# Hybrid mixer layer on eight cores: where x and the attention scores are transposed, and where squares are summed

**Trace summary.** How to read it: one execution, slowest core, us unless ns; L and a number is a source line. 1 busy time by engine, 2 the same in 40 slices (tenths; PEclk the granted TensorE clock), 3 DMA queues, 4 the chain that set the end, 5 groups by cost and what they waited for, 6 DMA issues and landing times.

```text
span 1325.7 us, 18198 instructions; the slowest of 8 cores (1299.7 to 1325.7 us)
## 1 busy us (share of the span) xinstructions
PE 1239.0 (93%) x6480; PEld 590.0 (45%) x6480; DVE 472.8 (36%) x764; ACT 481.7 (36%) x882; POOL 109.5 (8%) x121
## 2 busy tenths in 40 slices
PE   6688289999999999999998999999989999999995
PEld 3233134444444445555554444444434444444442
DVE  4255333232222343244452222222222453443433
ACT  4264242222222433222224555555542222222221
POOL 1000000000000000000000000000002222222221
PEclk9898799999999999999999999999989999999998
DMA  8979995303001494445264000216780182433321
GB/s 195 211 185 214 122 115 127 83 17 84 21 17 41 131 166 89 87 105 106 58 122 99 17 17 16 49 35 122 172 267 0 44 341 93 165 128 121 112 79 64
DMA packets 61114, 140.47 MB, mean 106 GB/s; under 512 B 32961, under 2 KB 45377, under 8 KB 47313
## 3 DMA queue, kind: packets, MB, share of 16 engines
q1 hardware_dynamic: 53394, 88.45, 22.6%
q0 software_dynamic: 7632, 50.86, 22.2%
HBM read 153.39 MB, written 29.36 MB: 138 GB/s over the span
## 4 chain that ended last, share of the span: by engine, by line
PE 84%; DMA 9%; ACT 2%; DVE 2%; SPq 1%; issue 1%; POOL 0%; DVEq 0%; ACTq 0%; POOLq 0%
PE ps L276 83%; DMA mem_pages<-x 6%; DMA mem_pages<-w_pages 2%; DMA mem_pages<-mem_pages 1%; DVE mem_pages L388 1%; PE ps L279 1%; ACT mem_pages L384 1%; SPq L410 1%; PE ps L644 1%; ACT mem_pages L499 0%; ACT mem_pages L497 0%; ACT mem_pages L638 0%; POOL mem_pages L291 0%; DVE mem_pages L980 0%; ACT stat L253 0%
## 5 line engine op out<-in xcount | busy, mean ns | idle before, releaser
L276 PE MATMUL ps<-mem_pages 128*128 128x512 bf16 (+2 forms) x5760 | 1211.2, 371 | 54.6 <-DMA mem_pages<-mem_pages 29.5
L276 PEld LDWEIGHTS ps<-mem_pages 128*128 128x128 bf16 x5760 | 554.8, 98 | 670.3 <-issue 76.4
L634 ACT ACTIVATE mem_pages<-mem_pages,small_c 128x512 bf16<-128x512 f32 x96 | 68.8, 716 | 289.7 <-DVE mem_pages L692 156.8
L1029 DVE SCALAR_TENSOR_TENSOR mem_pages<-ps,stat,mem_pages 128x512 f32<-128x512 f32 x128 | 96.0, 750 | 165.0 <-PE ps L276 153.5
L1034 ACT ACTIVATE jk<-mem_pages 128x512 bf16<-128x512 f32 x64 | 40.3, 630 | 224.3 <-DVE mem_pages L1029 224.3
L1037 POOL TENSOR_TENSOR mem_pages<-mem_pages 128x512 f32<-128x512 f32 x64 | 81.1, 1267 | 273.0 <-ACT jk L1034 273.0
L291 POOL DMA_DIRECT2D mem_pages<-w_pages x52 | 27.6, 538 | 823.1 <-PE ps L276 195.6
L814 DVE TENSOR_TENSOR mem_pages<-mem_pages 128x526 f32<-128x526 f32 (+3 forms) x80 | 56.0, 700 | 80.6 <-ACT mem_pages L808 75.6
L681 DVE TENSOR_TENSOR mem_pages<-ps,mem_pages 128x512 f32<-128x512 f32 x32 | 22.1, 692 | 159.2 <-PE ps L276 159.2
L667 DVE CAST mem_pages<-ps 128x512 bf16<-128x512 f32 (+1 forms) x24 | 14.5, 603 | 158.9 <-PE ps L276 158.9
L384 ACT ACTIVATE mem_pages<-mem_pages 128x2048 bf16<-128x2048 f32 (+1 forms) x19 | 36.2, 1904 | 75.7 <-DMA mem_pages<-x 75.7
(11 more groups left out here) (56 smaller groups left out, 410.5 us busy)
## 6 DMA issues: line engine op xcount, KB each, us to landing
mem_pages<-w_pages POOLq DMA_DIRECT2D x44, 1024.0 KB, 11.0
mem_pages<-x SPq DMA_DIRECT2D x32, 1024.0 KB, 7.2
out<-mem_pages SPq DMA_DIRECT2D x15, 1024.0 KB, 4.7
y_scr<-mem_pages SPq DMA_DIRECT2D x96, 128.0 KB, 2.2
mem_pages<-y_scr SPq DMA_DIRECT2D x12, 1024.0 KB, 10.5
mem_pages<-w_pages POOLq DMA_DIRECT2D x8, 512.0 KB, 17.7
mem_pages<-mem SPq DMA_DIRECT2D x2, 1024.0 KB, 9.9
mem_pages<-mem_norm SPq DMA_DIRECT2D x1, 1024.0 KB
```

The costliest lines, as they stand in the source:

```text
L276: return lambda e: e.matmul(out, lhsT=lhsT, rhs=rhs, start=start, stop=stop)
L634: P.op("act", lambda e: e.activation(out=yv, in_=tmp, func=AF.Copy, scale=gbr[:, c:c + 1]), reads=[tmp_b[i], gbr_b], writes=[ring_b[r]])
L1029: P.op("dve", lambda e, br=br: e.scalar_tensor_tensor(out=ov, in0=psb(bks[br]), scalar=sc(rc + br * 16), in1=ov, op0=ALU.mult, op1=ALU.add ...
```

**Starting point.**

| | before |
|---|---|
| time, median of 3 runs | 1326.15 us (1324.95 to 1326.52) |
| the profiled execution | 1327.29 us, span of its slowest core 1325.7 us |
| spans of the 8 cores | 1299.7 to 1325.7 us |
| TensorE, matmuls (PE) | 1239.0 us busy, 93% |
| VectorE, ScalarE, GpSimd | 472.8, 481.7, 109.5 us busy |
| chain that ended last | TensorE 84%, DMA 9%, ScalarE 2%, VectorE 2% |
| DMA | 140.47 MB, 61114 packets, of which 32961 under 512 B |

**Task.**

```python
def pool_mixer(xa, w_pool, scale):
    B, S, _ = xa.shape
    xg = xa.reshape(B, S, POOL_GROUPS, POOL_GROUP_DIM).astype(jnp.float32)
    csum = jnp.cumsum(xg, axis=1)                        # inclusive prefix sums
    t = jnp.arange(1, S + 1, dtype=jnp.float32)          # number of positions seen
    outs = []
    for g, w in enumerate(POOL_WINDOWS):
        cg = csum[:, :, g]                               # (B, S, Cg)
        lower = jnp.pad(cg[:, :S - w], ((0, 0), (w, 0), (0, 0)))  # csum[t - w], 0 if t < w
        count = jnp.minimum(t, float(w))[None, :, None]
        outs.append((cg - lower) / count - xg[:, :, g])
    d = jnp.stack(outs, axis=2).astype(xa.dtype)         # (B, S, G, Cg)
    y = jnp.einsum('bsgc,gcd->bsgd', d, w_pool)
    return y.reshape(B, S, POOL_WIDTH) * scale

def spatial_gating(u, v, ln_g, ln_b, w_s, b_s):
    B, S, _ = v.shape
    n_chunks = S // SGU_CHUNK
    vn = layernorm(v, ln_g, ln_b)
    vc = vn.reshape(B, n_chunks, SGU_CHUNK, SGU_HEADS, SGU_HEAD_DIM)
    causal = jnp.tril(jnp.ones((SGU_CHUNK, SGU_CHUNK), dtype=bool))
    w = jnp.where(causal[None], w_s, jnp.zeros_like(w_s))      # (H, T, T)
    z = jnp.einsum('hts,bnshd->bnthd', w, vc) + jnp.transpose(b_s)[None, None, :, :, None]
    return u * z.reshape(B, S, SGU_WIDTH)

def memory_cross_attention(q, k, v):
    B, S, _ = q.shape
    M = k.shape[1]
    qh = q.reshape(B, S, XATTN_HEADS, XATTN_HEAD_DIM)
    kh = k.reshape(B, M, XATTN_HEADS, XATTN_HEAD_DIM)
    vh = v.reshape(B, M, XATTN_HEADS, XATTN_HEAD_DIM)
    s = jnp.einsum('bshd,bmhd->bhsm', qh, kh).astype(jnp.float32) * (1.0 / math.sqrt(XATTN_HEAD_DIM))
    p = jax.nn.softmax(s, axis=-1).astype(vh.dtype)
    o = jnp.einsum('bhsm,bmhd->bshd', p, vh)
    return o.reshape(B, S, XATTN_WIDTH)

def reference(x, mem, norm_pre, w_in, pool_w, pool_scale, sgu_ln_g, sgu_ln_b, sgu_w, sgu_b,
              mem_norm, w_kv, branch_norm, w_out, norm_post):
    mem_n = rmsnorm(mem, mem_norm)                        # (B, M, D), shared by all layers
    for l in range(DEPTH):
        h = rmsnorm(x, norm_pre[l])                       # (B, S, D)
        proj = jnp.einsum('bsd,de->bse', h, w_in[l])      # (B, S, IN_WIDTH)
        xa, ga, u, vb, gb, q, gc = split_cols(proj, IN_SPLITS)
        k_m, v_m = split_cols(jnp.einsum('bmd,de->bme', mem_n, w_kv[l]), (XATTN_WIDTH, XATTN_WIDTH))

        ya = pool_mixer(xa, pool_w[l], pool_scale[l]) * jax.nn.silu(ga)
        yb = spatial_gating(u, vb, sgu_ln_g[l], sgu_ln_b[l], sgu_w[l], sgu_b[l]) * jax.nn.silu(gb)
        yc = memory_cross_attention(q, k_m, v_m) * jax.nn.silu(gc)

        g_a, g_b, g_c = split_cols(branch_norm[l], BRANCH_WIDTHS)
        y = jnp.concatenate([rmsnorm(ya, g_a), rmsnorm(yb, g_b), rmsnorm(yc, g_c)], axis=-1)
        out = jnp.einsum('bse,ed->bsd', y, w_out[l])
        x = x + rmsnorm(out, norm_post[l])
    return x

```

**Change tried.** TensorE transposes all 16 tiles of x in the v stage, a tile ahead of its matmuls; only the 16 rows of the halo still go by DMA. The order of the first four tiles is new, and x loads 5 to 7 are issued earlier. In `finish_y` ScalarE writes the squares in float32, GpSimd adds those of the eight channel groups of a branch, and one set of four one-column matmuls per branch and 512 tokens takes the sum over channels. mem is loaded, normalized and transposed during the gating stage instead of the pooling stage. In the attention stage the normalized scores are transposed by DMA, and the softmax is made two blocks ahead. The first unit of the output projection is put in front of the last part of the last attention block. Weight pages are requested at somewhat other points.

```diff
-    def xs_view(i):
-        return vb(gain["xs_p"] * PG_B + (i % 2) * 4096, 2048)
+    def xs_slot(i):
+        if i in gain["extra"]:
+            return gain["extra"][i]
+        return vb(gain["xs_p"] * PG_B + (i % 2) * 4096, 2048), gain["xs_b"][i % 2]
...
+        sqo, sqb = (gain["junk"][0], gain["junk"][1]) if i in gain["early"] else (xs, xsb)
+        P.op("act", lambda e: e.activation(out=sqo, in_=xt, func=AF.Square, scale=D ** -0.5, accum_out=c),
+             reads=[xb], writes=[sqb, stb])
...
     W2, W3, W4 = wbuf(("v", 0, 1)), wbuf(("v", 1, 0)), wbuf(("v", 1, 1))
     x_a(0)
     x_a(1)
+    x_a(2)
     x_pe(0)
-    x_a(2)
+    x_a(3)
     x_pe(1)
-    x_a(3)
+    x_load(4, [W2[1].wtok])
+    x_load(5, [W4[0].wtok])
+    x_load(6, [W4[1].wtok])
+    x_load(7)
+    v_mm(0, 0, 0, 0)
+    v_mm(1, 0, 0, 0)
     x_pe(2)
-    x_load(4, [W2[1].wtok])
-    for tt in range(3):
-        v_mm(tt, 0, 0, 0)
+    v_mm(2, 0, 0, 0)
     x_pe(3)
     v_mm(3, 0, 0, 0)
     for tt in range(4):
         v_mm(tt, 0, 0, 1)
-    x_load(5, [W3[1].wtok])
     x_a(4)
-    x_dma(4)
-    x_load(6, [W4[1].wtok])
+    for part in range(2):
+        for tt in range(4):
+            v_mm(tt, 0, 1, part)
+    drop(*VN, dyn=False)
+    take(*VN)
+    vn_b += [nbuf("vn%d" % tt, VN[tt // 4]) for tt in range(NTT)]
+    for kh, part in ((0, 0), (0, 1), (1, 0), (1, 1)):
+        for tt in range(3):
+            v_mm(tt, 1, kh, part)
+            if (kh, part) == (1, 1):
+                v_ln(tt)
+    x_pe(4, (7, 7))
     x_a(5)
-    x_dma(5)
-    x_load(7)
-    for hf, kh in ((0, 1), (1, 0)):
-        for part in range(2):
-            for tt in range(4):
-                v_mm(tt, hf, kh, part)
-    for tt in range(4):
-        v_mm(tt, 1, 1, 0)
-    for tt in range(4):
-        v_mm(tt, 1, 1, 1)
-        v_ln(tt)
+    v_mm(3, 1, 0)
+    v_mm(3, 1, 1)
+    v_ln(3)
...
     for tt in range(4, NTT):
         v_mm(tt, 0, 0)
         v_mm(tt, 0, 1)
+        if tt + 1 < NTT:
+            x_pe(tt + 1)
         if tt + 2 <= NTT:
             x_a(tt + 2)
-            x_dma(tt + 2)
+        if tt + 2 == NTT:
+            x_dma(NTT)
         v_mm(tt, 1, 0)
...
+            pump(1, cap=8)
         if tt == 5:
             sgu_load()
         if tt == 7:
             sgu_mask()
-            pump(1)
+            pump(2)
...
-    sq_b = [stg_buf("sq%d" % i, 12288 + i * 1024, 1024) for i in range(3)]
+    sq_b = [stg_buf("sq%d" % i, 12288 + i * 2048, 2048) for i in range(2)]
+    acc_p = dyn()
+    acc_v = [vf(acc_p * PG_B + t * 2048, 512) for t in range(4)]
+    acc_b = [nbuf("acc%d" % t, acc_p) for t in range(4)]
...
         ystore.setdefault((tb, br), []).append(tok)
-        P.op("act", lambda e: e.activation(out=sq, in_=tmp, func=AF.Square), reads=[tmp_b[i]], writes=[sq_b[i]])
+        first = ch == 0
+        dst, dst_b = (acc_v[tb], acc_b[tb]) if first else (sq_v[rr["sq"] % 2], sq_b[rr["sq"] % 2])
+        P.op("act", lambda e: e.activation(out=dst, in_=tmp, func=AF.Square), reads=[tmp_b[i]], writes=[dst_b])
+        if first:
+            return
+        rr["sq"] += 1
+        last = ch == 7
+        acc = acc_v[tb]
+        accl_v, accl_b = accl_s[tb % 2]
+        P.op("pool", lambda e: e.tensor_tensor(out=accl_v if last else acc, in0=acc, in1=dst, op=ALU.add),
+             reads=[dst_b, acc_b[tb]], writes=[accl_b if last else acc_b[tb]])
+        if not last:
+            return
...
+                                                            skip_group_check=True))
+            P.group("pe", fns, reads=[accl_b], writes=[ssb])
+        pend.append((ss_group, rr["pj"] + 2))
...
     def proj(key, col0, tb, b):
+        if len(pend) and pend[0][1] <= rr["pj"]:
+            pend.pop(0)[0]()
+        rr["pj"] += 1
...
+    xm_p = dyn()
+    xt_p[0] = xt_p[1] = xm_p
+    xt_b[0] = xt_b[1] = nbuf("xm", xm_p)
+    gain["p"] = dyn()
...
+    memn_b = [[nbuf("memn%d" % m, memn_p)] for m in range(2)]
+    nt_load(0, mem_d[0:128])
+    dma_sp(page_f(gain["p"]), mem_norm_d.partition_broadcast(128), writes=[gain["b"]], sem="d_g")
...
+    A0 = VN[0]
     for h in range(8):
         for tb in range(NTB):
             b_block(h, tb)
+            if (h, tb) == (1, 0):
+                mem_a(0)
+                nt_load(1, mem_d[128:256])
+            if (h, tb) == (1, 2):
+                mem_b(0)
+            if (h, tb) == (2, 0):
+                mem_a(1)
+            if (h, tb) == (2, 2):
+                mem_b(1)
+                drop(xm_p, gain["p"], gain["xs_p"])
             if h == 7:
                 drop(VN[tb], dyn=False)
+                if tb == 0:
+                    take(A0)
+                    poolw_b = nbuf("poolw", A0)
+                    dma_pool(vb(A0 * PG_B, 2048), pool_w_d, writes=[poolw_b], sem="d_m2")
         if h % 2 == 1:
             wdone(("u", h // 2), ("gb", h // 2))
-        pump(keep=1, cap=6 if h < 5 else 5)
+        pump(cap=6 if h > 1 else 4)
...
-            if g == 0 and tb < 2:
-                mem_a(tb)
-            if g == 0 and tb == 2:
-                mem_b(0)
-                mem_b(1)
-                drop(xm_p[0], xm_p[1], gain["p"], gain["xs_p"])
...
+            P.op("dve", lambda e, q=q: e.tensor_scalar(out=spn_v[n % 2][:, q * 256:(q + 1) * 256], in0=sp_v[q],
+                                                       scalar1=sc(ST_RI + k4 + q), scalar2=None, op0=ALU.mult),
+                 reads=[C0["p_b"][q], kb], writes=[C0["pn_b"][n % 2][q]])
         bfree(bp, bp + 1)
+        P.op("sp", lambda e: e.dma_start_transpose(out=pt_v[n % 2].rearrange("p (k t) -> p k t", k=8),
+                                                   in_=spn_v[n % 2]),
+             reads=C0["pn_b"][n % 2], writes=[C0["pt_b"][n % 2]], dma_sem="d_pt%d" % (n % 2))
...
-        bt = balloc()
-        ptv = psb_bf(bt).rearrange("p (m t) -> p m t", m=2)
-        for q in range(4):
-            fns = [tr(ptv[:, mc, q * 128:(q + 1) * 128], spn_v[q][:, mc * 128:(mc + 1) * 128])
-                   for mc in range(2)]
-            P.group("pe", fns, reads=[C0["pn_b"][q], id_b], writes=[bank[bt]])
-        P.op("act", lambda e: e.copy(out=pt_v.rearrange("p m t -> p (m t)"), in_=psb_bf(bt)),
-             reads=[bank[bt]], writes=[C0["pt_b"]])
         cst[n]["sis"] = [silu_of(bg) for bg in bgs]
-        bfree(bt, *bgs)
+        bfree(*bgs)
...
-            fns = [mm(psb(bo), vmem[:, mc, c0:c0 + 128], pt_v[:, mc, :], mc == 0, mc == 1) for mc in range(2)]
-            P.group("pe", fns, reads=[C0["pt_b"], kv_b], writes=[bank[bo]])
+            ptm = pt_v[n % 2].rearrange("p (q m t) -> p m q t", q=4, m=2)
+            fns = [mm(psb(bo).rearrange("p (q t) -> p q t", q=4), vmem[:, mc, c0:c0 + 128], ptm[:, mc], mc == 0,
+                      mc == 1) for mc in range(2)]
+            P.group("pe", fns, reads=[C0["pt_b"][n % 2], kv_b], writes=[bank[bo]])
...
+    c_1a(1)
+    c_1a_copy(1)
+    c_1b(1)
...
-        if n + 1 < len(blocks):
-            c_1a(n + 1)
-            c_1a_copy(n + 1)
+        if n + 1 == len(blocks):
+            gp["p"] = dyn()
+            gp["b"] = nbuf("gpost", gp["p"])
+            dma_sp(page_f(gp["p"]), norm_post_d.partition_broadcast(128), writes=[gp["b"]], sem="d_g")
+            flush_ss()
+            take_orow(0)
+            wo_unit(0, 0)
+        if n + 2 < len(blocks):
+            c_1a(n + 2)
+            c_1a_copy(n + 2)
         c_3(n)
-        if n + 1 < len(blocks):
-            c_1b(n + 1)
+        if n + 2 < len(blocks):
+            c_1b(n + 2)
+        if tb == 1:
+            wdone(("q", hh))
         if tb == 3:
-            wdone(("q", hh), ("gc", hh))
+            wdone(("gc", hh))
...
             if tb == 2:
                 wo_load(2)
...
+            if db == 0 and tt == 0:
+                continue
             if db == 0:
                 take_orow(tt)
             wo_unit(tt, db)
+            if db == 0 and tt == 1:
+                flush_ss()
+                for tb in range(1, 4):
+                    branch_rstd(tb)
```

More of the change, by code:

```diff
@@ L186, in build_program @@
     small = sb("small_c", [128, 112], F32)
+    accl = sb("accl", [128, 1024], BF16)
+    accl_s = [(accl[:, i * 512:(i + 1) * 512], Buf("accl%d" % i)) for i in range(2)]
     jk = sb("jk", [128, 512], BF16)
@@ L392, in nt_pe @@
     def nt_pe(i, dests, dest_bufs, banks):
-        xsb, xs = gain["xs_b"][i % 2], xs_view(i)
+        xs, xsb = xs_slot(i)
         for half in range(2):
@@ L408, in nt_dma @@
     def nt_dma(i, out, dest_bufs, np=128):
-        xs = xs_view(i)[0:np]
-        P.op("sp", lambda e: e.dma_start_transpose(out=out, in_=xs), reads=[gain["xs_b"][i % 2]],
+        xs, xsb = xs_slot(i)
+        xs = xs[0:np]
+        P.op("sp", lambda e: e.dma_start_transpose(out=out, in_=xs), reads=[xsb],
              writes=dest_bufs, dma_sem="d_tr%d" % (i % 2))
@@ L417, in build_program @@
     gain["xs_b"] = [nbuf("xs0", PS1), nbuf("xs1", PS1)]
+    gain["extra"] = {i: (vb(VN[2] * PG_B + (i % 2) * 4096, 2048), nbuf("xse%d" % i, VN[2])) for i in (2, 3)}
```

(56 more changed lines are left out.)

19 lines of the change are left out of this document (5 added, 14 removed).

**Effect.** The kernel now needs 0.63% less time.

| | before | after |
|---|---|---|
| time, median | 1326.15 us | 1317.74 us |
| ratio, 95% interval | | 0.9937 [0.9915, 0.9959] |
| profiled execution, span of its slowest core | 1327.29, 1325.7 us | 1316.7, 1315.2 us |
| spans of the 8 cores | 1299.7 to 1325.7 us | 1305.9 to 1315.2 us |
| TensorE (PE), GpSimd (POOL) busy | 1239.0, 109.5 us | 1226.3, 215.3 us |

What follows compares the result with a forecast made beforehand. TensorE was taken to bound the kernel wherever not starved. Gains of 47 (start), 5.8 (squares), 14.4 (attention) and 5 (passage), less 3 for earlier weight pages, made 69 us: 1326 - 69 = 1257 us, range 1236 to 1284.

Steps and rivals of the forecast that it cites:

- run off the path: Squares: the GpSimd adds that replace one-column matmuls were claimed to run off the path, at no cost.
- the start: v stage: twelve x transposes moved from DMA to TensorE, ending the stage near 168 us instead of 215, gain 47 us.
- Sixteen transposes: v stage: sixteen 128x128 transposes on TensorE at 1.86 us, making a tile 7.07 + 1.86 = 8.9 us.
- forecast of 168: End of the v stage: could be near 163 us, put at 168 because x must arrive at 1 MB per tile.
- Taking 84 of 96 groups of one-column matmuls away: Squares: one-column matmuls are 6.6 us of the chain, and 84 of 96 groups go, gain 5.8 us.
- The transposes of scores: Attention: eight transposes, 0.90 us, leave TensorE in each of 16 blocks, gain 14.4 us; the DMA transpose has slack.
- The passage to the output projection: From attention to the output projection: TensorE idled 5.4 us, of which 5 us were counted as gain.
- The mem part: Loading and preparing mem in the gating stage instead of pooling: nothing taken for it.
- The way in which it was to become slower: Attention: score transposes stall behind weight pages, 9 us in each of 16 blocks, 144 us, time 1401 us; slower 0.05.

**Why the prediction was wrong.**

The main cause of the small result is a burst of transfers at the end of attention, in which TensorE stood for 34.8 us, and what brings it about is the part that was taken to be free: the adds on GpSimd. The prediction's step was that these adds "run off the path", and this is the step that failed. GpSimd also requests the weight pages, in program order, so a request now stands behind adds that wait for ScalarE, block by block. Before the change GpSimd ran ahead and asked for the first six pages of the output projection between 686 and 898 us; after it, it asks for them at 886 and 918 us and for three more at 929. The six of 918 and 929 us fall together with three transfers that are needed just there: the y pages, the last transpose of scores, and the gain row of the last norm. y then took 41.2 us to land instead of 9.2, and the last transpose 39.6 us, where it took 3.1 us with the weight pages held back. The same adds cost the pooling stage 10 us.

That the adds do this is shown, not only argued. With the squares summed by TensorE again, and nothing else undone, the kernel took 1295.0 instead of 1317.7 us, the wait for y fell from 34.8 to 8.8 us, and pooling returned from 289.9 to 279.7 us. The burst needs the order of the requests as well: with the adds kept and the same transfers put in the order of need the kernel took 1293.1 us, with both 1280.0 us. That this order hurts because the deeper pipeline (softmax two blocks ahead) and the first unit of the output projection, put into the attention stage, leave little work between the last requests and their use is argued; no run undoes these two. Of the 61 us between forecast and result the two repairs together bring back 38; most of the rest is the start, which was sized at 47 us and is worth 25 to 29.

Repairing one victim of the burst at a time did nothing: with the y request a block earlier the kernel took 1317.5 us (the wait moved to the last transpose, 46.2 us on its way), with the scores transposed by TensorE 1318.5 us (it moved to the gain row, 37.6 us on its way); TensorE ran freely again at 976.8 to 978.0 us in all of them. The first theory, that the y request simply came too late, fell with this. Holding the weight pages back alone gave 1310.4 us: y and the transposes were quick and the weights late.

Why small packets suffer most can be read from the wait itself: from 930 to 950 us the weight queue and SyncE's queue moved 447 packets each, which were 3.27 MB for the weights and 0.11 MB for SyncE. y stood behind the last transpose, whose packets the small ones are by their size; with the scores transposed by TensorE the wait for y was 7.5 us. The Trainium skill, page "DMA: Bandwidth & Descriptors" (section "Queues, rings and completion order"), says that a DMA engine alternates between the queues that have work, one packet at a time. The trace agrees: it counts 447 packets in either queue.

Point by point:

- Moving the x transposes to TensorE was forecast at 47 us; the v stage became 29.1 us shorter on the profiled cores, and alone on the old kernel the move gave 24.6 us (1301.6 us). The mechanism was right. The start was misread. The prediction let the gating stage begin at 215 us, where the first sum of squares stands in the timeline; but that sum is issued some blocks late, and the 140 matmuls in front of it hold three gating blocks (3 x 36) besides the last tile's 32. The stage had ended at 193.7 us, and the gating stage likewise at 424.9 and not at 447 us. Sixteen transposes were priced at 1.86 us, read where TensorE waited around them; in a full queue they cost 0.89 us. That the stage ended at 164.6 us for a forecast of 168 is in part luck: a tile took 7.8 us (transposes at 74.77 and 82.57 us) and not 8.9, some 14 us less for twelve tiles, but waits and the new order of the first tiles let the twelve begin some 15 us later than at 56 us (164.6 less 12 x 7.8).
- Only the cores that were behind had that much to win: four cores reached the pooling stage at 401 to 402 us before, four at 420 to 425; after, all do at 390 to 394 us.
- Taking 84 of 96 groups of one-column matmuls away was forecast at 5.8 us, with the adds at nothing. The gating stage did gain 3.0 us, but pooling lost 10.2 us (a page requested at 590 instead of 556 us, and a wait for a sum), and the output projection's pages came late and bunched. GpSimd was looked at as an engine with idle time, not as the queue that issues the loads.
- The transposes of scores were forecast at 14.4 us, and a block did become 0.91 us shorter, 16.70 to 15.79 us, times 16. Right in the main: 0.16 of the 0.91 us are the one-column matmuls that the block also lost.
- The passage to the output projection was to gain 5 us and cost 34.8 us of waiting. The share of time that the DMA engines were busy in the whole attention stage, 0.22, was used to call the DMA engines free; the passage itself had 0.90 already before the change, in a row that the prediction went by and read only for TensorE's idle time.
- The mem part, moved from pooling to gating, cost and gave nothing that shows: with the adds undone pooling took 279.7 us and gating about 231 us, both as before.
- The way in which it was to become slower, score transposes stalled by weight pages, is close to what happened, but in the last block only and not in all sixteen; TensorE waited there for y, which stood behind the transpose.

**What to carry to other kernels.**

Work moved to an idle engine isn't off the path if that engine also issues the loads, in order: in this kernel its requests then ran no further ahead than the results that its adds waited for. Transfers in flight together delayed each other, so ask first for what is needed next, and price a place where the DMA engines are full by the DMA share of that place, not of its stage.

**What the runs showed of the hardware.**

- A transpose by DMA of 128 x 1024 bf16 landed 3.1 us after its request when the weight pages were held back, and 39.6 and 46.2 us after it beside six of them.
- Two busy queues moved packet for packet: 447 each from 930 to 950 us, 7.3 KB a packet in the one and 0.25 KB in the other.
- The request itself became slow: three y requests took SyncE 12.68 us to issue amid the weight traffic, and 1.60 us in the kernel before.
- A stop can be dearer than its length: after TensorE's two waits of 3.2 and 3.3 us in pooling the granted clock was 0.91 over 31.6 us and 0.73 over 11.2 us, which is by estimate (length times the missing share) 2.8 and 3.0 us more. After the next wait, of 3.6 us, it was 1.00.
